# Two-layer hybrid decoder step: twelve on-chip copies of the first slot issued from a second queue, and the last normalisation shared out differently

### What does this kernel compute?

```python
for l in range(DEPTH):
    h = rmsnorm(x, norm_mix_pre[l])
    (a_b, a_c, a_u, b_p, c_q, c_f, c_i, c_g, d_a, d_g) = jnp.split(h @ w_in[l], N_BLOCKS, axis=-1)
    ...
    yc, st = hgrn2(c_q, c_f, c_i, c_g, lower[l], s_hgrn[:, l], hgrn_norm[l])
    u = d_a * jax.nn.sigmoid(d_g)
    yd, buf = causal_dwconv(u, s_conf[:, l], conf_dw[l])            # width 31
    yd = jax.nn.silu(layernorm(yd + conf_b[l], conf_ln_g[l], conf_ln_b[l]))
    mix = jnp.concatenate([ya, yb, yc, yd], axis=-1) @ w_out[l]
    x = x + rmsnorm(mix, norm_mix_post[l])
    h = rmsnorm(x, norm_ffn_pre[l])
    ff = (jax.nn.silu(h @ w_gate[l]) * (h @ w_up[l])) @ w_down[l]
    x = x + rmsnorm(ff, norm_ffn_post[l])                           # last line: the end of the kernel
```

### What does the change do?

Of the 16 copies of each group, in the first slot only, 6 are issued by ScalarE's queue (step `spread`), which stands in ScalarE's list behind `p1c:0.1` for group 0 and behind `v:0.1` for group 1, and they have semaphores of their own. In the last feed-forward ScalarE loads the table of Ln and Exp at its first whole-tile `down` step instead of in `end_stats`. In the second column part VectorE multiplies and adds blocks 0 to 4 (as 3 and 2) instead of all 8 (as 4, 2 and 2), GpSimd does blocks 5 to 7, and the stores are cut to match: ScalarE's queue stores blocks 3 and 4, SyncE's blocks 0 to 2 and 5 to 7.

```diff
+FIRST_SPREAD = ((2, 2), (2, 3), (3, 0), (3, 1), (3, 2), (3, 3))
...
-        "... p1b:0.1 cq:0.1 p1c:0.0 dg:0.0 p1c:0.1 v:0.0 p1d:0.0 "
-        "dg:0.1 v:0.1 p1d:0.1 v:0.2 ac:0.0 ca:0.0 ...
+        "... p1b:0.1 cq:0.1 p1c:0.0 dg:0.0 p1c:0.1 spread:0.0 v:0.0 p1d:0.0 "
+        "dg:0.1 v:0.1 spread:0.1 p1d:0.1 v:0.2 ac:0.0 ca:0.0 ...
...
         def gpsimd(pool):
...
+            cols = PARTS[1]
+            r = RSTF[:, cols].unsqueeze(1).broadcast_to([128, 3, cols.stop - cols.start])
+            pool.wait_ge(dve_done, ("x2", LAST, 7))
+            pool.wait_ge(act_done, ("rs", 4, LAST, 1))
+            for m in (5, 6, 7):
+                pool.wait_ge(act_done, ("ff", LAST, m, 1))
+            pool.tt(MO[:, 5:8, cols], FF[:, 5:8, cols], r, ALU.mult).then_inc(pool_done, ("nt", LAST, 5, 1))
+            pool.wait_ge(pool_done, ("nt", LAST, 5, 1))
+            pool.tt(FF[:, 5:8, cols], XB[LAST % 2][:, 5:8, cols], MO[:, 5:8, cols], ALU.add).then_inc(pool_done, ("x4", LAST, 5, 1))
...
         def cv(g, c):
...
                 pe.wait_ge(udx_in[c], ("udx", g))
+                if g == 0:
+                    pe.wait_ge(udx0_in[c], "udx")
...
+            def spread(g, c):
+                act.wait_ge(dve_done, ("udp", 0, c))
+                act.wait_ge(dve_done, "udx0")
+                for s, b in FIRST_SPREAD:
+                    n = 540 if s < 3 else 539
+                    act.dma(UDX[32 * s:32 * s + 32, c, b, 0:n], UDp[32 * b:32 * b + 32, c, s:s + n]).then_inc(udx0_in[c], "udx")
...
         def down(g, m, a):
...
+                if g == LAST:
+                    act.load(LN_EXP)
...
         def end_stats(g, a):
...
-                    act.wait_ge(dve_done, ("x4", g, 4, 1))
-                    act.dma(yT[g % NTILE, 4:6, :, cols].rearrange("k p n -> p k n"), FF[:, 4:6, cols]).then_inc(y_out)
+                    act.wait_ge(dve_done, ("x4", g, 3, 1))
+                    act.dma(yT[g % NTILE, 3:5, :, cols].rearrange("k p n -> p k n"), FF[:, 3:5, cols]).then_inc(y_out)
...
         def end_norm(g, a):
...
-                for k, n in ((0, 4), (4, 2), (6, 2)) if a == 1 else ((0, 4), (4, 4)):
+                for k, n in ((0, 3), (3, 2)) if a == 1 else ((0, 4), (4, 4)):
...
         def spread_ud(g, c):
...
                     for b in range(4):
+                        if (s, b) in FIRST_SPREAD and g == 0:
+                            continue
                         sp.dma(UDX[32 * s:32 * s + 32, c, b, 0:n], UDp[32 * b:32 * b + 32, c, s:s + n]).then_inc(udx_in[c], ("udx", g))
...
-                        for k, n in ((0, 4), (6, 2)) if a == 1 else ((0, 4), (4, 4)):
-                            sp.wait_ge(dve_done, ("x4", LAST, k, a))
+                        for k, n in ((0, 3), (5, 3)) if a == 1 else ((0, 4), (4, 4)):
+                            if k == 5:
+                                sp.wait_ge(pool_done, ("x4", LAST, 5, 1))
+                            else:
+                                sp.wait_ge(dve_done, ("x4", LAST, k, a))
```

More of the change, by code:

```diff
@@ L549, in build_program @@
         slot_of = dict(units)
-        pe_done, act_done, dve_done = Tally("pe_done"), Tally("act_done"), Tally("dve_done")
+        pe_done, act_done, dve_done, pool_done = Tally("pe_done"), Tally("act_done"), Tally("dve_done"), Tally("pool_done")
         w_in_slot = [Tally("w_in_slot%d" % i, 16) for i in range(NSLOT)]
@@ L565, in build_program @@
         udx_in = [Tally("udx_in%d" % c, 16) for c in range(2)]
+        udx0_in = [Tally("udx0_in%d" % c, 16) for c in range(2)]
         outs = x_out + [y_out] + hs_out + [cpa_out, cpb_out, cpd_out, csa_out, csb_out, csd_out, hp_out]
-        tallies = [pe_done, act_done, dve_done] + w_in_slot + [cst_in, par_in, mat_in, sa_in, sb_in, sd_in]
-        tallies += [t for b_ in x_in for t in b_] + sh_in + udx_in + wb_out + outs
+        tallies = [pe_done, act_done, dve_done, pool_done] + w_in_slot + [cst_in, par_in, mat_in, sa_in, sb_in, sd_in]
+        tallies += [t for b_ in x_in for t in b_] + sh_in + udx_in + udx0_in + wb_out + outs
         mbank, fbank = Banks(PM), Banks(PF)
@@ L1090, in end_stats @@
                 if a == 1:
-                    act.wait_ge(dve_done, ("x4", g, 4, 1))
-                    act.dma(yT[g % NTILE, 4:6, :, cols].rearrange("k p n -> p k n"), FF[:, 4:6, cols]).then_inc(y_out)
-            steps = {"mat": mat, "sq": sq, "stats": stats, "ac": ac, "bp": bp, "bw": bw, "dg": dg, "cv": cv, "zb": zb, "ln1": ln1, "ln2": ln2,
+                    act.wait_ge(dve_done, ("x4", g, 3, 1))
+                    act.dma(yT[g % NTILE, 3:5, :, cols].rearrange("k p n -> p k n"), FF[:, 3:5, cols]).then_inc(y_out)
+            steps = {"mat": mat, "spread": spread, "sq": sq, "stats": stats, "ac": ac, "bp": bp, "bw": bw, "dg": dg, "cv": cv, "zb": zb, "ln1": ln1, "ln2": ln2,
                      "e": down_half, "t4": end_stats,
```

### What does the profiler show before the change?

How to read it: one execution, slowest core, us unless ns; L and a number is a source line. 1 busy time by engine, 2 the same in 40 slices (tenths; PEclk the granted TensorE clock), 3 DMA queues, 4 the chain that set the end, 5 groups by cost and what they waited for, 6 DMA issues and landing times.

```text
span 1643.0 us, 37918 instructions; the slowest of 8 cores (1637.0 to 1643.0 us)
## 1 busy us (share of the span) xinstructions
PE 1576.1 (96%) x14064; PEld 1285.0 (78%) x14064; DVE 836.8 (51%) x1784; ACT 739.1 (45%) x1180; POOL 517.3 (31%) x967
## 2 busy tenths in 40 slices
PE   5768999999999999999999999999999999999997
PEld 3546787888788887888878888788887888788886
DVE  4767641446544565354763556625654456535312
ACT  4454524442655334643356335554255443564113
POOL 2312343223234232233423243122333422222221
PEclk9979999999999999999999999999999999999999
DMA  9965999875679867559957698577597984544644
GB/s 218 206 162 138 189 206 209 145 225 182 170 163 220 260 176 206 147 172 259 221 151 180 212 215 201 116 133 230 161 194 200 213 258 140 161 125 145 188 129 144
DMA packets 128116, 302.62 MB, mean 184 GB/s; under 512 B 23408, under 2 KB 38640, under 8 KB 127648
## 3 DMA queue, kind: packets, MB, share of 16 engines
q0 software_dynamic: 90624, 247.20, 62.1%
q1 hardware_dynamic: 36464, 51.65, 10.0%
q10 hardware_dynamic: 848, 1.34, 0.3%
HBM read 290.02 MB, written 70.97 MB: 220 GB/s over the span
## 4 chain that ended last, share of the span: by engine, by line
PE 83%; DMA 5%; DVE 4%; SPq 3%; issue 2%; ACT 1%; POOL 0%; DVEq 0%; ACTq 0%; POOLq 0%
PE pf L105 54%; PE pm L105 29%; SPq L141 3%; DMA WR<-w_up_u 1%; DMA XB<-xT 1%; DVE FFR L114 1%; DMA XB<-x 1%; DMA WR<-w_gate_u 1%; DMA WR<-w_down_u 1%; DVE NTMP L122 1%; DVE MR L114 1%; DMA UDX<-FFR 0%; ACT KTOK L111 0%; PE pm L108 0%; DVE ACTB L114 0%
## 5 line engine op out<-in xcount | busy, mean ns | idle before, releaser
L105 PE MATMUL pf<-HF,WR 128*128 128x272 bf16 x5632 | 676.3, 279 | 3.5 <-DMA WR<-w_up_u 1.3
L105 PEld LDWEIGHTS pf<-HF,WR 128*128 128x128 bf16 x5632 | 546.2, 98 | 111.7 <-issue 11.9
L141 POOL DMA_DIRECT2D WR<-wb x533 | 286.2, 539 | 705.4 <-PE pf L105 387.6
L105 PE MATMUL pf<-ACTB,WR 128*128 128x272 bf16 (+1 forms) x2728 | 320.6, 278 | 0.7 <-DMA WR<-w_down_u 0.3
L105 PEld LDWEIGHTS pf<-ACTB,WR 128*128 128x128 bf16 x2728 | 265.7, 98 | 49.1 <-issue 1.9
L111 ACT ACTIVATE TMPF<-pf 128x544 f32<-128x544 f32 x176 | 109.6, 623 | 346.2 <-PE pf L105 306.4
L114 DVE TENSOR_TENSOR ACTB<-pf,TMPF 128x544 bf16<-128x544 f32 x176 | 127.1, 722 | 252.9 <-PE pf L105 188.3
L105 PE MATMUL pm<-H,WR 128*128 128x272 bf16 x1920 | 235.7, 281 | 5.1 <-DVE H L122 2.7
L105 PEld LDWEIGHTS pm<-H,WR 128*128 128x128 bf16 x1920 | 188.0, 98 | 44.7 <-issue 9.7
L111 ACT ACTIVATE MR<-pm 128x544 f32<-128x544 f32 (+4 forms) x178 | 92.0, 526 | 207.1 <-PE pm L105 205.0
L93 ACT ACT_TABLE_LOAD x112 | 143.7, 1283 | 3.0 <-PEq L394 1.1
(11 more groups left out here) (147 smaller groups left out, 1389.0 us busy)
## 6 DMA issues: line engine op xcount, KB each, us to landing
WR<-wb POOLq DMA_DIRECT2D x500, 256.0 KB, 3.8
wb<-WR POOLq DMA_DIRECT2D x158, 256.0 KB, 6.9
WR<-w_down_u POOLq DMA_DIRECT2D x64, 256.0 KB, 6.0
WR<-w_gate_u POOLq DMA_DIRECT2D x43, 256.0 KB, 6.5
WR<-w_up_u POOLq DMA_DIRECT2D x43, 256.0 KB, 6.8
WR<-w_in_u POOLq DMA_DIRECT2D x40, 256.0 KB, 7.8
x<-FFR SPq DMA_DIRECT2D x32, 272.0 KB, 9.3
XB<-x SPq DMA_DIRECT2D x32, 272.0 KB, 7.8
```

The lines of the kernel that those rows point to most:

```text
L105: return Ins(self.h and self.h.matmul(out, lhsT=lhsT, rhs=rhs, start=start, stop=stop))
L141: return Ins(self.h and self.h.dma_start(out=out, in_=in_))
```

### What were the times without the change?

| what | value |
|---|---|
| time, median (lowest to highest) | 1644.77 us (1644.57 to 1757.66) |
| profiled execution, own time | 1644.95 us |
| its span on the slowest core (all cores) | 1643.0 us (1637.0 to 1643.0) |
| TensorE busy | 1576.1 us (96%) |
| VectorE / ScalarE / GpSimd busy | 836.8 / 739.1 / 517.3 us |
| 44 to 56 us: TensorE, VectorE, ScalarE busy, DMA share | 9.69, 7.47, 6.58 us, 0.79 |
| 56 to 69 us: the same | 11.29, 10.45, 2.07 us, 1.09 |
| 69 to 80 us: the same | 6.93, 8.86, 3.94 us, 1.03 |
| 80 to 90 us: the same | 3.47, 6.70, 5.04 us, 1.02 |

### Faster or slower?

Change in run time: +0.17%.

The kernel after takes 1648.39 us (median), the kernel before 1645.92 us beside it. The ratio is 1.0017 with a 95% interval of 1.0010 to 1.0024, so the change costs 2.8 us (1.6 to 3.9). It was forecast to gain 3.3.

A forecast was written before the change was run, and what follows sets the result against it. It took the order of the lists to bound the first slot, where no engine is full, and unbroken VectorE work the end. 2 + 1.3 = 3.3 us off 1644.8 gave 1641.5 us, range 1637.5 to 1646.0.

The forecast's parts named there:

- 2 us from the first slot: First slot: earlier loads of tile 1 outweigh ScalarE's issuing; about 2 us gained, passed on to the end by full TensorE.
- 1.3 from the end: Last norm, second column part: VectorE does five blocks, GpSimd three, ending level with the shortened VectorE; counted as 1.3 us gained.
- five blocks on VectorE end 1.7 us earlier: End of the kernel: VectorE's five blocks end at about 1638.2 us instead of 1639.86, 1.7 us earlier.
- three waits for late copies and loads: First slot: TensorE waits 1.88 us for copies, ScalarE 1.71 and 1.84 for XB; together 5.4 us, all expected to go.
- The price of ScalarE's issues: First slot: two groups of six issues, about 0.6 us each, delay VectorE's work at 55.33 us by 3.4 us, mostly kept.
- The early table: End: loading ScalarE's Ln and Exp table earlier gives nearly nothing, since RSTF of the second part is ready only at 1634.95 us.
- The rival: Whole kernel: ScalarE's issues cost 6 us and more, XB waits stay, GpSimd ends later than VectorE did; 1649 us, no separate chance.
- the waits for XB: First slot: ScalarE's 1.71 and 1.84 us waits for XB; expected to go, though full DMA engines might keep a little.

The follow-up runs named there:

- the first slot alone: Against the kernel before: only 12 first-slot copies moved to ScalarE's queue, end as before; ratio 1.0005 (0.9996 to 1.0014), 0.8 us slower.
- the end alone: Against the kernel before: only early table, blocks 5 to 7 on GpSimd and cut stores; SyncE issues all copies; ratio 1.0020 (1.0011 to 1.0030), 3.3 us slower.

### Why was the prediction wrong?

The forecast was 3.3 us faster: 2 us from the first slot and 1.3 from the end. Measured: 2.8 us slower (ratio 1.0017, 1.0010 to 1.0024). Both terms had the wrong sign. In the profiles the end, from ScalarE's Exp for the second column part to the end of the span, costs 1.7 us (10.0 instead of 8.3), and the first slot 0.9.

**Main cause: at the end GpSimd and VectorE took turns instead of working side by side, and the end became 1.7 us longer.** The step that failed is that five blocks on VectorE end 1.7 us earlier, since three blocks cost 0.8 us an operation and two 0.62, while GpSimd does its three beside them. The durations were about right, the running beside was not, and the prediction gave no reason for it. Without the other engine at work, VectorE does three blocks in 0.86 us and two in 0.62, and GpSimd three in 1.59. Together VectorE took 0.86, 2.07, 2.01, 0.62 us, GpSimd 2.27 and 2.03. The times fit one rule: whoever is at work holds the other off until it is done. On the slowest core VectorE's second operation starts at 1638.21 us and would need 0.86; GpSimd's first ends at 1639.57, and VectorE's ends 0.71 later, at 1640.28. GpSimd's second starts at 1639.71, and ends 1.46 after VectorE has finished, at 1641.74; VectorE's third ends 0.47 after that, at 1642.21. So GpSimd's 3.19 us of work (1.59 + 1.60) were put in line with VectorE's, in exchange for 1.7 us taken off it (two operations on three blocks). That is 1.5 us more work in line; 0.6 of them were spared, as each of the four operations that were held off ended 0.13 to 0.15 us sooner after its release than it takes alone. Over the second part VectorE thus ended 0.9 us later instead of 1.7 earlier. With the three blocks on VectorE again and everything else of the change kept, VectorE's part was back at the 5.30 us of before, on every core, and 1.3 of the 1.7 us were gone; its first five blocks were done 3.6 us after that Exp, 1.7 us before the last three, as forecast for five. In the kernel's time this does not show as clearly: that kernel was still 2.5 us slower than before (1.0 to 3.8).

All these operations have two inputs in on-chip memory. The Trainium skill (SBUF — State Buffer, "Who interferes with whom") says that a tensor_tensor of VectorE with both inputs in SBUF contends with GpSimd's reads, that the pair of ports which the two share is an exclusive lock, and that the one that comes second is blocked fully. The trace agrees: 0.86 us became 2.07 and 1.59 became 2.27, and the two engines' work adds up.

The other 0.8 of the 1.7 us lies behind VectorE's last operation, 3.8 us to the end of the span instead of 3.0. Transfers stop 1.8 us after that operation in both kernels; from there to the end of the span it is 2.0 us instead of 1.2. The last store now goes through ScalarE's queue and not SyncE's. The other kernels are in line with that: where SyncE issued the last store (before, the first slot alone, the 12 copies left out, the three blocks back on VectorE) this last stretch is 1.2 to 1.4 us, and where ScalarE did (the change, the end alone) it is 2.0. No run changed the queue alone, so the cause is not shown.

**The first slot, 0.9 us by the traces.** From the first copy into UDX to the first product with w_out it took 65.2 us instead of 64.3. The direction of both parts was right, and both sizes were off.
- The forecast took three waits for late copies and loads, 5.4 us together on one core, as time to be gained. The loads were issued 8.1 us earlier (60.48 us instead of 68.60), and the waits did go, on every core. In the mean of the cores they were 4.5 us; with the 12 copies issued by nobody, all of them gone and ScalarE free, the stretch shrank by 3.4 us and the kernel by 4.3 (0.9974, 0.9964 to 0.9983). The step that failed is the adding up of waits of two engines, as if all lay on one chain.
- The price of ScalarE's issues was forecast as 3.4 us of delay for VectorE, most of which stays. VectorE's step (the first product into ACTB) came 4.5 us later on the slowest core and 6.0 in the mean, and 4.4 were left at w_out: the stretch is 65.3 us with ScalarE's copies and 60.8 without any. Each group of six issues took 3.9 to 5.1 us. The first delays the gate of group 1, which feeds the copies of group 1, so ScalarE can issue the second group only 8 us after the first (53.02 and 44.84 us), in front of steps that the recurrence needs. The delay goes round through VectorE and back to ScalarE; the forecast counted it only in part.
- Net 3.4 − 4.4 = −1.0 us, against 65.3 − 64.3 = 1.0 seen. Timed by itself the first slot costs 0.8 us on the slowest core, with an interval (−0.7 to 2.3) that holds zero, and 1.5 us (0.8 to 2.1) in the mean span of the cores.

**The early table.** It was forecast to give nearly nothing, and that was right: VectorE stood 0.93 us before the second RSTF instead.

**The rival.** The way to the other side named in the prediction (ScalarE's issues hold the recurrence back by 6 us and more, full DMA engines keep the waits for XB, GpSimd ends later than VectorE did) came to 1649 us. The time was near, but by luck. VectorE was held back by 6.0 us, of which 4.4 were left at w_out; the XB waits went; and GpSimd was done 5.0 us after the second Exp, before the 5.3 us at which VectorE had been done before. The cause at the end was that GpSimd held up VectorE, not that GpSimd itself came last.

**What stays open.** The end alone timed 3.3 us slower (1.8 to 4.9), and 2.9 in the mean span of the cores, where the traces show 1.7; the two halves timed alone sum to 4.1 us, the whole change to 2.8. The intervals allow for the second, barely for the first.

### What carries over to other kernels?

Work given from VectorE to GpSimd shortens the end only if the two can run at once. When both read two operands from on-chip memory, as here, count GpSimd's time on top of VectorE's. Issues on a compute engine's queue cost that engine their full time, here about 0.7 us each; look for a place where its next step feeds nobody (not tried here), and follow the delay round the ring of engines once. Waits of different engines don't add up to a gain: 4.5 us of them went in the mean, and 3.4 us were gained. One core is also a poor measure of a delay: VectorE's step came 4.5 us later on the slowest core and 6.0 in the mean.

### What did the hardware show that I had not expected?

- VectorE and GpSimd excluded each other for whole operations: 0.86 us became 2.07, 0.62 became 2.01, and GpSimd's 1.59 and 1.60 became 2.27 and 2.03. On 672 elements of f32 per partition GpSimd alone takes 1.85 times VectorE's time (1.59 / 0.86).
- Six small copies issued from ScalarE's queue occupied it for 3.9 to 5.1 us on every core of the kernel after, 0.65 us each and more.
- Full DMA engines did not keep earlier loads from landing earlier: up to 3.4 us of the first slot hung on loads being issued 8 us earlier, though the DMA share was about 1 there (from 69 to 80 us 1.03 before, 1.04 after, and 1.01 with the 12 copies left out).
- Where ScalarE's queue issued the last store, 2.0 us passed from the last transfer to the end of the span; where SyncE's did, 1.2 to 1.4 us. No run isolates it.
